# First norm of a transformer layer: shift weights loaded first, scale tiles kept, and the first token chunk finished row block by row block

**Trace summary.** The page is one execution under the profiler, slowest core; times in us unless marked ns, Lnnn a source line. Parts: engine busy times, 40 slices in busy tenths (PEclk is TensorE's granted clock), DMA queues, the critical chain, the costliest instruction groups (busy, mean ns, idle before and its releaser), DMA issues. The chain is left out here.

```text
span 1317.1 us, 17162 instructions; the slowest of 8 cores (1302.4 to 1317.1 us)
## 1 busy us (share of the span) xinstructions
PE 1250.2 (95%) x6326; PEld 1026.5 (78%) x6326; DVE 920.6 (70%) x1373; ACT 544.9 (41%) x854; POOL 250.2 (19%) x358
## 2 busy tenths in 40 slices
PE   7699899999999999999999999999989999997998
PEld 2378778888888888788878888889768887576886
DVE  2768587877887888888856565788773342565886
ACT  3364123223223222223355454365464334446775
POOL 0025333343434434344200020000002100000000
PEclk9799999999999999999999999999999999997999
DMA  8522865756766766766789775587431000165992
GB/s 272 185 80 79 237 204 178 261 170 206 252 176 220 235 195 209 224 198 203 233 259 298 235 237 169 158 255 241 160 80 49 1 16 1 39 249 214 307 354 100
DMA packets 94277, 245.04 MB, mean 186 GB/s; under 512 B 11633, under 2 KB 25329, under 8 KB 91249
## 3 DMA queue, kind: packets, MB, share of 16 engines
q1 hardware_dynamic: 86450, 220.86, 52.4%
q0 software_dynamic: 7744, 23.08, 5.8%
HBM read 205.87 MB, written 38.03 MB: 185 GB/s over the span
## 5 line engine op out<-in xcount | busy, mean ns | idle before, releaser
L61 PE MATMUL bank<-b_hi,s_hi 128*128 128x512 f32 x624 | 248.3, 398 | 5.8 <-DVE b_lo L651 3.8
L62 PE MATMUL bank<-b_lo,s_hi 128*128 128x512 f32 x624 | 243.9, 391 | 0.0
L63 PE MATMUL bank<-b_hi,s_lo 128*128 128x512 f32 x624 | 243.3, 390 | 0.0
L61 PEld LDWEIGHTS bank<-b_hi,s_hi 128*128 128x128 f32 x624 | 117.7, 189 | 31.6 <-issue 4.3
L63 PEld LDWEIGHTS bank<-b_hi,s_lo 128*128 128x128 f32 x624 | 117.6, 188 | 25.0
L62 PEld LDWEIGHTS bank<-b_lo,s_hi 128*128 128x128 f32 x624 | 117.8, 189 | 24.0 <-issue 1.7
L365 DVE CUSTOM_DVE_ANT_0 ada_w<-ada_w,cond_context 128x1024 f32<-128x1024 f32 x80 | 99.3, 1241 | 42.1 <-DMA ada_w<-in_w_ada 42.0
L61 PE MATMUL bank<-yu_hi,yw_hi 128*128 128x512 f32 x308 | 120.6, 392 | 4.1 <-DVE yu_lo L1292 4.1
L63 PE MATMUL bank<-yu_hi,yw_lo 128*128 128x512 f32 x308 | 119.9, 389 | 0.0
L62 PE MATMUL bank<-yu_lo,yw_hi 128*128 128x512 f32 x308 | 119.8, 389 | 0.0
L61 PE MATMUL bank<-bc_hi,s_hi 128*128 128x256 f32 x352 | 103.0, 293 | 16.7 <-DVE v L1013 8.6
(11 more groups left out here) (333 smaller groups left out, 2799.3 us busy)
## 6 DMA issues: line engine op xcount, KB each, us to landing
ada_w<-in_w_ada SPq DMA_DIRECT2D x80, 512.0 KB, 4.4
w_raw<-in_f_in SPq DMA_DIRECT2D x44, 512.0 KB, 6.3
g_raw<-in_f_in SPq DMA_DIRECT2D x11, 2048.0 KB, 12.6
yu_raw<-u_op SPq DMA_DIRECT2D x77, 256.0 KB, 4.3
w2s<-in_f_out POOLq DMA_DIRECT2D x88, 128.0 KB, 4.0
w_s<-w2s POOLq DMA_DIRECT2D x44, 256.0 KB, 4.1
u_op<-v SPq DMA_DIRECT2D x44, 256.0 KB, 4.9
yw_raw<-w_s SPq DMA_DIRECT2D x44, 256.0 KB, 3.3
```

The source lines that it names most:

```text
L61: pe.matmul(acc, w[0], x[0], start=start, stop=False)
L62: pe.matmul(acc, w[0], x[1], start=False, stop=False)
L63: return pe.matmul(acc, w[1], x[0], start=False, stop=stop)
```

**Old kernel.**

| | us |
|---|---|
| median of 2 runs | 1318.13 (1316.09 to 1320.17) |
| the profiled execution, its own time | 1318.93 |
| its span (slowest core; all cores 1302.4 to 1317.1) | 1317.1 |
| TensorE busy | 1250.2 (95%) |
| VectorE busy | 920.6 (70%) |
| ScalarE busy | 544.9 (41%) |
| GpSimd busy | 250.2 (19%) |

**Computes.**

```python
m_lat = jnp.split(jax.nn.silu(c) @ w_ada[l] + b_ada[l], N_MOD, axis=-1)              # 9 vectors: shift, scale, gate, ...
m_ctx = jnp.split((jax.nn.silu(c_ctx) @ w_ada[l] + b_ada[l])[None], N_MOD, axis=-1)
h = rmsnorm(x, g_pre) * (1 + scale) + shift                                           # the first norm
a, b = jnp.split(h @ w_in, 2, axis=-1)                                                # 2816 columns each
y = (jax.nn.silu(a) * b) @ w_out
return x + MACARON_WEIGHT * gate * rmsnorm(y, g_post)
```

**Modification.** The loads are put in another order: four tiles of shift weights, the first chunk of x, the constants, the other shift tiles, the weights of step 0, four scale tiles, the weights of step 1, four scale tiles, the context and the second chunk. The scale tiles get eight buffers, so that none is overwritten, and VectorE takes them for the latent conditioning first (finishing the gain of a row block at once) and for the context afterwards. Scaling x by the root moves to GpSimd as a plain multiply. ScalarE applies gain and shift, once to write the high part and once to rewrite x, so that VectorE's low part is a plain subtraction and the later shift of x is gone. The plain weights of both steps have eight places of their own. TensorE takes the first chunk row block by row block through all four (step, weight tile) pairs, then the sums of the other two norms, which stood between the blocks before; then follow the context products of n = 0, the second chunk for n = 0, the context products of n = 1 and the second chunk for n = 1. ScalarE squares the context and the second chunk after the first chunk is done, and writes their high parts after both roots. The high part of the t that reuses the second chunk's place, and the first load of a unit, wait for the end of the plain steps. The diff, cut to its core:

```diff
-        ada_a_w = put("ada_a_w", [P, 4, D], F32, at=kb(32))
...
+        ada_a_w = put("ada_a_w", [P, DK, D], F32, at=kb(32))
+        ada_a_junk = put("ada_a_junk", [P, D], F32, at=kb(180))
...
-        n1_sq = put("n1_sq", [P, 4, BANK], F32, at=kb(80))
...
+        PLAIN_AT = (88, 92, 96, 100, 120, 124, 128, 152)
+        plain_hi = [put(f"plain_hi{i}", [P, 4, P], F32R, at=kb(PLAIN_AT[i])) for i in range(8)]
+        plain_lo = [put(f"plain_lo{i}", [P, 4, P], F32R, at=kb(PLAIN_AT[i] + 2)) for i in range(8)]
...
         def ada_a_load(sp, k):
             if k >= 4:
-                sp.wait_ge(ada_mul, (k - 3) * 2)
-            sp.dma_start(ada_a_w[:, k % 4], w_ada[k]).then_inc(ada_a_in[k // 2 % 2], 16)
+                sp.wait_ge(shift_mm, DK)
+            sp.dma_start(ada_a_w[:, k], w_ada[k]).then_inc(ada_a_in[k // 2], 16)
         UNIT_SLOTS = [(1, 2), (1, 3)] + [(n, i) for n in range(2, FJ) for i in range(4) if (n, i) != (7, 2)]
...
                 sp.wait_ge(b_lo_s, B_LOWS)
+                sp.wait_ge(p_mm, 2 * PLAIN)
...
             dve.tensor_tensor(mods[:, 0], bank[:, 1, 0:2 * DK].rearrange("p (k c) -> p k c", c=2), bada_sb[:, 0],
-                              ALU.add).then_inc(gains_done, 1)
-            dve.wait_ge(gains_done, 2)
+                              ALU.add).then_inc(gains_done, 2)
+            link(dve, "dve", dve.scalar_tensor_tensor(out=gain_pre[:, 0], in0=bada_sb[:, 1], scalar=1.0,
+                                                      in1=pre_sb[:, 0], op0=ALU.add, op1=ALU.mult))
         def modulation(dve, out, w, by, junk):
             dve.tensor_tensor_reduce(out=junk, in0=w, in1=by, scale=1.0, scalar=0.0, op0=ALU.mult, op1=ALU.add,
                                      accum_out=out).then_inc(ada_mul, 1)
-        def ada_a_tile(dve, k):
+        def ada_a_tile(dve, k, c):
+            n = DK * c + k
             if k == 0:
-                dve.wait_ge(cond_silu, 5)
-            dve.wait_ge(ada_a_in[k // 2 % 2], 32 * (k // 4 + 1))
-            for c in range(2):
-                if 2 * k + c >= 2:
-                    dve.wait_ge(ada_mul, 2 * k + c - 1)
-                modulation(dve, mods[:, 1, k, c:c + 1], ada_a_w[:, k % 4], cond_all[c][:, :], ada_a_junk[:, c])
+                dve.wait_ge(cond_silu, 3 + 2 * c)
+            dve.wait_ge(ada_a_in[k // 2], 32)
+            if n:
+                dve.wait_ge(ada_mul, n)
+            modulation(dve, mods[:, 1, k, c:c + 1], ada_a_w[:, k], cond_all[c][:, :], ada_a_junk[:, :])
+        def latent_scale(dve, k):
+            dve.wait_ge(ada_mul, k + 1)
+            dve.scalar_tensor_tensor(out=gain_pre[:, 0, k, 0:1], in0=mods[:, 1, k, 0:1], scalar=pre_sb[:, 0, k, 0:1],
+                                     in1=gain_pre[:, 0, k, 0:1], op0=ALU.mult, op1=ALU.add).then_inc(scale_s, 1)
+        def context_scale(dve):
+            dve.wait_ge(ada_mul, 2 * DK)
+            link(dve, "dve", dve.tensor_tensor(mods[:, 1, :, 1], mods[:, 1, :, 1], pre_sb[:, 0, :, 1], ALU.mult))
+            dve.tensor_tensor(gain_pre[:, 0, :, 1], gain_pre[:, 0, :, 1], mods[:, 1, :, 1], ALU.add).then_inc(scale_s, 1)
...
-            return bank[:, (1, 5, 6)[q], 0:CTX if q == 1 else BANK]
...
+            if q == 2 and k == 0:
+                pe.wait_ge(n1_root, 2)
...
+        def n1_scale(pool, q, k):
             if k == 0:
-                dve.wait_ge(n1_root, q + 1)
-            c, x = int(q == 1), n1_x(q, k)
-            dve.scalar_tensor_tensor(out=x, in0=x, scalar=gain_pre[:, 0, k, c:c + 1], in1=n1_rstd(q), op0=ALU.mult,
-                                     op1=ALU.mult).then_inc(n1_scaled, 1)
+                pool.wait_ge(n1_root, q + 1)
+            x = n1_x(q, k)
+            pool.tensor_tensor(x, x, n1_rstd(q), ALU.mult).then_inc(n1_scaled, 1)
         def n1_high(act, q, k):
             act.wait_ge(n1_scaled, DK * q + k + 1)
-            c = int(q == 1)
-            act.activation(n1_split(q, k)[0], n1_x(q, k), ACT.Identity, bias=mods[:, 0, k, c:c + 1]).then_inc(b_hi_s, 1)
+            act.wait_ge(scale_s, k + 1 if q == 0 else DK + 1)
+            act.wait_ge(gains_done, 2)
+            c, x = int(q == 1), n1_x(q, k)
+            by, shift = gain_pre[:, 0, k, c:c + 1], mods[:, 0, k, c:c + 1]
+            act.activation(n1_split(q, k)[0], x, ACT.Identity, bias=shift, scale=by)
+            act.activation(x, x, ACT.Identity, bias=shift, scale=by).then_inc(b_hi_s, 1)
         def n1_low(dve, q, k):
             dve.wait_ge(b_hi_s, DK * q + k + 1)
-            c = int(q == 1)
...
+            dve.tensor_tensor(lo, n1_x(q, k), hi.bitcast(F32), ALU.subtract).then_inc(b_lo_s, 1)
...
             if i == 4:
-                act.wait_ge(p_mm, PLAIN + 4)
+                act.wait_ge(p_mm, 2 * PLAIN)
...
-            if g >= RING:
-                entry_read(act, g - RING)
-            act.activation(s_hi[g % RING][:, :, :], s_source(n, e), ACT.Copy).then_inc(s_hi_s, 1)
+            if g >= 8:
+                entry_read(act, g - 6 if g < 8 + RING else g - RING)
+            act.activation(s_of(n, e)[0][:, :, :], s_source(n, e), ACT.Copy).then_inc(s_hi_s, 1)
...
+            return (plain_hi[g], plain_lo[g]) if g < 8 else (s_hi[g % RING], s_lo[g % RING])
...
+        def plain_step(pe, n, tile, h, k):
             acc = bank[:, PLAIN_BANK[n][tile + 2 * h]]
-            if n and h == 0:
+            if n and h and k == 0:
...
+            if k % 4 == 0:
+                pe.wait_ge(s_lo_s, entry(n, 2 * tile + k // 4) + 1)
+            pe.wait_ge(b_lo_s, 2 * DK * h + k + 1)
+            w_hi, w_lo = s_of(n, 2 * tile + k // 4)
+            last = split3(pe, acc, (w_hi[:, k % 4], w_lo[:, k % 4]), n1_split(2 * h, k), k == 0, k == DK - 1)
+            if k == DK - 1:
+                last.then_inc(p_mm, 1)
...
         def first_tensor(pe):
-            def context_sums(k):
-                for i in range(2):
-                    if k < 4:
-                        n1_sum(pe, 1, 2 * k + i)
-            plain_block(pe, 0, 0, 0, beside=context_sums)
-            plain_block(pe, 0, 1, 0, beside=lambda k: n1_sum(pe, 2, k))
-            context_product(pe, 0, 0)
-            context_product(pe, 0, 1)
-            plain_block(pe, 0, 0, 1)
-            plain_block(pe, 0, 1, 1)
-            plain_block(pe, 1, 0, 1)
-            plain_block(pe, 1, 0, 0)
-            context_product(pe, 1, 0)
-            plain_block(pe, 1, 1, 1)
-            plain_block(pe, 1, 1, 0)
-            context_product(pe, 1, 1)
+            for n in range(2):
+                for k in range(4):
+                    for tile in range(2):
+                        plain_step(pe, n, tile, 0, k)
+            for k in range(4, DK):
+                for n in range(2):
+                    for tile in range(2):
+                        plain_step(pe, n, tile, 0, k)
+            for q in (1, 2):
+                for k in range(DK):
+                    n1_sum(pe, q, k)
+            for tile in range(2):
+                context_product(pe, 0, tile)
+            for k in range(DK):
+                for tile in range(2):
...
             silu_plain(0, 0, 1)
             silu_plain(1, 0, 2)
+            for q in (1, 2):
+                for k in range(DK):
+                    n1_high(act, q, k)
             silu_ctx(0)
-            for k in range(4, DK):
-                n1_shift(act, 2, k)
-            s_high(act, 1, 1)
             t_high(act, 3)
-            s_high(act, 1, 2)
-            silu_plain(0, 1, 5)
-            s_high(act, 1, 3)
-            for k in range(4):
-                n1_shift(act, 2, k)
-            silu_plain(1, 1, 6)
+            silu_plain(0, 1, 7)
+            silu_plain(1, 1, 8)
...
             t_sum(dve, 3)
-            s_low(dve, 1, 0)
-            s_low(dve, 1, 1)
             t_low(dve, 3)
             t_sum(dve, 4)
-            s_low(dve, 1, 2)
-            s_low(dve, 1, 3)
             t_sum(dve, 5)
             for i in range(4):
                 s_sum(dve, 2, i)
             t_low(dve, 5)
             times_plain(0)
-            times_plain(1)
             s_low(dve, 2, 0)
             t_sum(dve, 6)
             t_low(dve, 6)
+            times_plain(1)
+            s_low(dve, 2, 1)
             times_plain(2)
-            s_low(dve, 2, 1)
             t_low(dve, 4)
...
-            for k in range(DK):
+            for k in range(4):
+                shift_load(sp, k)
+            x_load(sp, 0)
+            for t, src in ((bada_sb, b_ada), (pre_sb, pre), (post_sb, post), (const_sb, consts_d)):
+                sp.dma_start(t[:], src).then_inc(consts_in, 16)
+            for k in range(4, DK):
+                shift_load(sp, k)
+            w1_load(sp, 0)
+            for k in range(4):
                 ada_a_load(sp, k)
-                shift_load(sp, k)
-                if k == 1:
-                    x_load(sp, 0)
-                if k == 3:
-                    w1_load(sp, 0)
-                    for t, src in ((bada_sb, b_ada), (pre_sb, pre), (post_sb, post), (const_sb, consts_d)):
```

(172 more changed lines are left out.)

13 lines of the change are left out of this document (removed).

**Forecast.** TensorE, nearly always busy from the Strassen steps on, was taken as the bound, set by the plain steps' end and VectorE's lateness behind it: 1318 + 7 + 4 = 1329 us, range 1315 to 1340 us.

**Effect.** Run time went up by 0.72%.

The changed kernel took 1328.03 us (median of 11 runs) against 1316.42 us for the kernel before (10 runs): ratio 1.0072, 95% interval 1.0052 to 1.0092, so it is slower by about 9.5 us. Two of the eleven runs were slow ones, in which one half of the chip ran at a lower clock; the ratio is taken without them, and the median of the other nine is 1326.89 us. The profiled execution has a span of 1323.6 us on its slowest core. By its page TensorE is busy for 1250.2 us, as long as before, VectorE for 912.8, ScalarE for 554.4 and GpSimd for 267.9 us: TensorE has the same work, and waits for it longer.

What follows compares the result with a forecast made beforehand.

Steps and rivals of the forecast that it cites:

- the first product starts 8 us earlier: Start of TensorE's products: no wait for all scale tiles, so a start at about 44.5 instead of 52.8 us.
- sums, roots, table load and two passes in a row leave TensorE idle for about 11 us: Between first chunk and context product: sums to 84 us, then about 11 us idle, to 96 us; before, 2.6 us.
- the plain steps end 7 us later: End of the plain steps: 37 us of dense products and 2 us for the clock, to about 134 us.
- a chain of four units, begun late, costs 4 us more: Behind the plain steps: the low part at 151.4 us hangs on four chained units, about 4 us more lost.
- the late wait for the end of the plain steps puts the last low part of the t's late: Last low part of the t's: 2 us behind the plain steps' end, where it began 5 us ahead.
- The rival of the forecast: Squares overlap better, idle gap is 4 us, unit chain catches up, early start survives: about 1315 us; no separate chance given.

**Why the prediction was right in its sum, and wrong in its parts.**

The forecast was 1329 us, made of 7 us for a later end of the plain steps and 4 us for a later chain of units. Measured were 1328.03 us. Direction and size held, in part by luck: the kernel before took 1316.4 us and not the 1318 us of the sum, the loss was 9.5 us by the ratio and not 11, the first term was too large and the second too small, and the second had the wrong nature.

- **Main cause of the measured loss.** In the changed kernel VectorE gets the last row block of the second token chunk late (it finishes its low part at 105.0 us instead of 91.1 us), because ScalarE now writes the high parts of the context and of the second chunk, two passes for each row block, only after both roots. So VectorE reaches the work behind it late: the t sums with their low parts, and then the modulation units. The first unit starts at 141.6 us instead of 132.1 us, 9.5 us later, and the kernel is 9.5 us slower. From step 2 on TensorE runs into VectorE's weight splits (3.71 and 3.79 us of wait for two low parts at 152 and 163 us; 3.23 us at 152 us before), so what VectorE has lost TensorE loses too. Over five kernels (the changed kernel, the late waits alone in the kernel before, and the changed kernel with the sums beside the products, with the context products last, and with these last and one ScalarE pass), the differences in time to the kernel before were +9.5, +4.2, +1.3, +7.2 and +3.8 us, and those in the start of VectorE's first unit +9.5, +4.1, +2.5, +8.8 and +4.8 us. With only the late waits put into the kernel before, whose plain steps still end on time, the kernel lost 4.2 us. With the sums put back beside the products, the plain steps of the changed kernel end 6.4 us earlier than before and the kernel is still not faster (ratio 1.0010): between 118 and 182 us TensorE is idle for 13.3 us, against 7.0 us in the kernel before and 10.8 us in the changed one (means of eight cores).
- **Step: the first product starts 8 us earlier.** Held: 45.1 us instead of 52.8. In the timeline the shift matmuls run without the wait of 6.26 us for a load that they had before, and the scale tiles are multiplied while products run. The forecast said 71 us for the end of the first chunk's products; it was 69.
- **Step: sums, roots, table load and two passes in a row leave TensorE idle for about 11 us.** Held, as 13.2 us. The last sum ends at 81.4 us; root, table load, two silus and the context's two passes keep ScalarE busy until 93.0 us, and VectorE's last low part of the context ends at 94.5 us. The full ring of four squares, with which ScalarE waits 8.14 us for TensorE's first sum, is why the squares come late, but TensorE lost only 1.53 us between its sums. With the sums put back beside the products the gap shrank to 4.4 us.
- **Step: the plain steps end 7 us later.** Mis-sized: 3.9 us later in the slowest cores' traces, 4.2 us as a mean of eight cores. The forecast had put the context product at 96 us (its own terms, 84 and 11 us, make 95); it came at 94.6 us, since the products before it were done 2 us earlier than said. The larger miss is in the rest, for which the forecast had 37 us of products and 2 us for the clock: it took 36.1 us. By the durations in the trace at full clock (24 products of 512 columns in 5.46 us, 24 of 256 columns in 2.87 us) the products alone are an estimated 33.3 us, and the lower clock costs an estimated 2.8 us: the granted clock was 0.80 of full speed between 94.6 and 110 us and 1.00 from there on; in the kernel before it was 1.00 from 89 to 130 us.
- **Step: a chain of four units, begun late, costs 4 us more.** The sign held and the reason did not. The forecast took the chain's own lateness behind the plain steps as an extra. Without its first four units the kernel before took 1303.0 us and the changed kernel 1315.5 us, so the chain costs 11 to 12 us in both, and a difference of 11 us between the kernels stays without it. VectorE behind the plain steps is late by 5.3 us more than before (first unit minus end of the plain steps, 10.5 against 5.2 us in the means), and that counts. Moreover, the two terms are not a sum of two causes: VectorE's queue from the last low part on decides, and the end of the plain steps only covers part of it.
- **Step: the late wait for the end of the plain steps puts the last low part of the t's late.** True as a mechanism (alone in the kernel before it made VectorE stand still for 7.0 us and cost 4.2 us), but nearly idle in the changed kernel, where VectorE waits only 1.20 us there because it is behind anyway. The forecast place, 2 us behind the end of the plain steps, held: 132.9 against 130.7 us. With the context products put last the first unit came just 1.3 us earlier in the traces, and the time fell by about 2 us, which the intervals do not tell from nothing.
- **The rival of the forecast** (the gap shrinks and the early start survives, 1315 us) did not come about. That a smaller gap would not have been enough was shown: with the gap at 4.4 us the time was 1318.0 us.
- **What stays open.** The 14 us on the last low part can be read off the timelines, as an estimate: ScalarE starts the first of the late high parts at 85.0 us, where before it started the second chunk's at 80.6 us (4.4 us); the context's passes then take until 92.9 us (7.9 us); and the second chunk, in two passes of ScalarE, takes 12.1 instead of 10.5 us from there to the end of the last low part (1.6 us). No single variant takes all of it away: sums put back beside the products took 6.2 us, leaving out ScalarE's second pass for the last two norms took 5.7 us, in a variant with the context products last, and both together were not tried. So no variant of the changed kernel in which VectorE arrives as early as before was measured. The delay of the changed kernel is 10.4 us at step 3, 10.5 us at step 21 and 8.8 us at the end of the span (means of eight cores); where the last 2 us go the runs do not say.

**What to carry to other kernels.**

When work is moved so that the busiest engine starts earlier, follow the other engines to the next point where the busiest one needs them, and compare their arrival there, not the end of the moved stage: here TensorE started 7.7 us earlier, and what counted was a subtraction on VectorE more than 100 us later. A short ring between two engines that both run in order (four squares here) ties the producer to the consumer's program order, so moving the consumer back moves the producer too: ScalarE stood still for 8.14 us here. And a delay that is there before and after a change, like the chain of units, is no term of the difference, however long it is.

**What the runs showed of the hardware.**

Beside GpSimd's multiply of two SBUF tiles, VectorE's subtraction of two SBUF tiles took more than twice as long. The group rows of the changed kernel, and then of a variant in which the norm sums stand beside the first chunk's products, between 70 and 106 us (count, busy us, mean ns, idle time before):

```profile
L662 DVE TENSOR_TENSOR bc_lo<-x_ctx,bc_hi 128x256 fp32r<-128x256 f32 x8 | 8.0, 1063 | 14.2 <-ACT x_ctx L657 14.2
```

```profile
L662 DVE TENSOR_TENSOR b_lo<-x,b_hi 128x512 fp32r<-128x512 f32 x8 | 10.5, 1374 | 4.7 <-ACT x L657 4.6
L662 DVE TENSOR_TENSOR bc_lo<-x_ctx,bc_hi 128x256 fp32r<-128x256 f32 x8 | 3.4, 426 | 5.1 <-ACT x_ctx L657 5.1
```

The same 128x256 subtraction took 1063 ns in the changed kernel, where GpSimd was scaling the second chunk (1.34 us for each row block), and 426 ns in the other, where GpSimd was idle at that time. There it was the 128x512 subtraction that fell together with the scaling, and took 1374 ns; in the variant with one ScalarE pass, where it came after the scaling, eight of them took 4.89 us, or 0.61 us each. GpSimd's own multiply hardly slowed in the changed kernel: 1.27 us for a row block while VectorE was idle, 1.34 us beside it. The slowing fits what the Trainium skill says in "SBUF — State Buffer", section "SBUF: two separate sides": the port pair that the two engines share is an exclusive lock, held for a whole instruction, and a VectorE instruction with two SBUF inputs needs it against a GpSimd one that reads SBUF. No run here isolates the lock itself. The forecast had not counted this cost: the change moved VectorE's scaling to an engine that then stood in VectorE's way. In the changed kernel it held back the context product by about 1 us, an estimate from the 1.5 us between ScalarE's last pass over the context and VectorE's last low part of it. When ScalarE's second pass was left out for the context and the second chunk, VectorE's eight context subtractions still took 8.85 us and the context product started no earlier.
